# Attention tail split between ScalarE, GpSimd and VectorE, and more probability copies on VectorE

### Which function is being tuned?

```python
def softmax_f32(s):
    return jax.nn.softmax(s.astype(jnp.float32), axis=-1)

def attend_ctx(q, k, v, scale):
    s = jnp.einsum('bqgrd,bkgd->bgrqk', q, k) * scale
    p = softmax_f32(s).astype(v.dtype)
    o = jnp.einsum('bgrqk,bkgv->bqgrv', p, v)
    return o.reshape(o.shape[0], o.shape[1], -1)
...
    p = softmax_f32(jnp.concatenate([s_nb, s_cx], axis=-1))
    p_nb = p[..., :kr * GRID_W].reshape(B, H, rows, GRID_W, kr, GRID_W).astype(v.dtype)
    p_cx = p[..., kr * GRID_W:].astype(v.dtype)
    o = (jnp.einsum('bhrqkw,brkwhd->brqhd', p_nb, v_band)
         + jnp.einsum('bhrqk,bkhd->brqhd', p_cx, v_ctx))
```

### Which lines change?

`OUT` becomes two buffers of 128 columns, taken in turn by units. VectorE copies only the reciprocals' 128 columns to the new `ROW` and multiplies the values by them straight out of PSUM; the bank is given back when that product is done. The subtractions into `F_lo` move from VectorE to GpSimd, whose additions of the mask and whose DMA issues are put between them. In units of 256 keys the only transposed group, and in units of 640 keys the second group, are copied by VectorE instead of ScalarE. TensorE waits for the last `F_lo` before the branches of the merge.

```diff
--- before.py
+++ after.py
@@ -70,7 +70,7 @@
 adab_loaded eps_set cb_silu mod_acc mod_fold sq_sum x_head x_reloaded x_spilled out_stored
 sq sq_pair ss y0 newton f_zero norm_u norm_hi norm_lo
 in_raw y_sq in_zn in_hi in_lo rope_shuf rope_step kr_copy nv_copy nv_tr nv_store tok_copy
-scores s_cross s_tab s_top s_max s_exp s_rinv s_tr s_pt s_pu s_pv s_out s_mul s_hi s_lo
+scores s_cross s_tab s_top s_max s_exp s_rinv s_tr s_pt s_pu s_pv s_row s_out s_hi s_lo
 sg_u sg_act sg_sq sg_y0 sg_step sg_vn sg_mix sg_add sg_o sg_hi sg_lo
 br_copy gate_sig gate_mul gate_add y_hi y_lo out_add
 up_lin up_tap up_conv up_act up_mul up_hi up_lo down_add""".split()
@@ -164,7 +164,7 @@
 
 def on_dve(x, g):
 
-    return x.kind != "na" and g == 1
+    return g == {2 * T // P: 1, 10: 1, 8: None, 4: 0}[2 * x.n // P]
 
 
 def copies_before(us, u, dve):
@@ -271,7 +271,7 @@
     us = units(l)
     n, g, tables = len(us), groups_before(us, len(us)), sum(x.table is not None for x in us)
     return dict(scores=n, s_max=n, s_exp=2 * n, s_rinv=n, s_tr=g, s_pt=copies_before(us, n, False),
-                s_pu=copies_before(us, n, True), s_pv=n, s_out=n, s_mul=n, s_hi=stores_before(us, n),
+                s_pu=copies_before(us, n, True), s_pv=n, s_row=n, s_out=n, s_hi=stores_before(us, n),
                 s_lo=stores_before(us, n), s_tab=2 * tables, s_top=tables)
 
 
@@ -348,7 +348,8 @@
         TMA = TM[:, :, :].rearrange("p a t -> p (a t)")
         PB = [[XY[:, 3840 + T * i:3840 + T * (i + 1)] for i in range(2)], [XY[:, 5376:5376 + T], TM[:, 4, :]]]
         PT = [TMA[:, 2 * T * i:2 * T * (i + 1)] for i in range(2)]
-        OUT, OUT_R = XY[:, 3584:3840], XY[:, 3712:3840]
+        OUT = [XY[:, 3584 + P * i:3584 + P * (i + 1)] for i in range(2)]
+        ROW = SGX[:, NAW:NAW + P]
         SQ, TT = [TM[:, 0, :], TM[:, 1, :]], TM[:, 4, :]
         NY0, NRT = TM[:, 2, :], TM[:, 3, :]
         NU = [SQ[0], SQ[1], NY0]
@@ -576,7 +577,7 @@
             pool.dma_start(PAR[:, :], par[0]).then_inc(S["par_loaded"], 16)
             pool.wait_ge(S["scale_acc"], 2 * KT)
             pool.dma_start(ROPE[:, :, :], rope_in).then_inc(S["rope_loaded"], 16)
-            units_done = 0
+            units_done = stores_done = 0
             for l in range(DEPTH):
                 p0 = PHASES * l
                 wait(pool, "mask_step", NHEAD * l)
@@ -598,21 +599,38 @@
                 pool.wait_ge(S["rope_loaded"], 16)
                 rotate(l)
 
-                pool.wait_ge(S["sg_lo"], 2 * (l + 1))
-                pool.wait_ge(S["s_pv"], units_done + units_until("mla", l))
-                pool.dma_start(TAB, bias_na[l]).then_inc(S["bias_loaded"], 16)
-                pool.dma_start(MASK, mask_na).then_inc(S["mask_loaded"], 16)
-                pool.wait_ge(S["bias_loaded"], 16 * (l + 1))
-                pool.wait_ge(S["mask_loaded"], 16 * (l + 1))
-                for h in range(NHEAD):
-                    if l == DEPTH - 1:
-                        pool.wait_ge(S["scores"], units_done + units_until("gs", l) - 2 + h)
-                    nc.gpsimd.tensor_tensor(TAB[:, h, :], TAB[:, h, :], MASK, ALU.add).then_inc(S["mask_step"], 1)
-                pool.wait_ge(S["s_pv"], units_done + units_until("gs", l))
-                pool.dma_start(CB[0], cb_in[0]).then_inc(cb_loaded[0], 16)
-                if l < DEPTH - 1:
-                    pool.dma_start(CB[1], cb_in[1]).then_inc(cb_loaded[1], 16)
-                units_done += len(units(l))
+                us = units(l)
+
+                def store_lo(u):
+                    pool.wait_ge(S["s_hi"], stores_done + stores_before(us, u + 1))
+                    for n, ((lo, x), (hi, _)) in enumerate(zip(f_pairs(F_lo, us[u], OUT[u % 2]),
+                                                               f_pairs(F_hi, us[u], OUT[u % 2]))):
+                        wait(pool, "s_lo", stores_done + stores_before(us, u) + n)
+                        nc.gpsimd.tensor_tensor(lo, x, hi.bitcast(F32), ALU.subtract).then_inc(S["s_lo"], 1)
+
+                pool.wait_ge(S["rope_step"], 3 * done_rope[0])
+                last_mla, last_gs = units_until("mla", l) - 1, units_until("gs", l) - 1
+                for u in range(len(us)):
+                    store_lo(u)
+                    if u == last_mla - 1:
+                        pool.wait_ge(S["sg_lo"], 2 * (l + 1))
+                        pool.wait_ge(S["s_pv"], units_done + last_mla + 1)
+                        pool.dma_start(TAB, bias_na[l]).then_inc(S["bias_loaded"], 16)
+                        pool.dma_start(MASK, mask_na).then_inc(S["mask_loaded"], 16)
+                    h = u - last_mla - 2
+                    if 0 <= h < NHEAD:
+                        pool.wait_ge(S["bias_loaded"], 16 * (l + 1))
+                        pool.wait_ge(S["mask_loaded"], 16 * (l + 1))
+                        pool.wait_ge(S["s_lo"], stores_done + stores_before(us, u + 1))
+                        nc.gpsimd.tensor_tensor(TAB[:, h, :], TAB[:, h, :], MASK, ALU.add).then_inc(S["mask_step"], 1)
+                        pool.wait_ge(S["mask_step"], NHEAD * l + h + 1)
+                    if u == last_gs:
+                        pool.wait_ge(S["s_pv"], units_done + last_gs + 1)
+                        pool.dma_start(CB[0], cb_in[0]).then_inc(cb_loaded[0], 16)
+                        if l < DEPTH - 1:
+                            pool.dma_start(CB[1], cb_in[1]).then_inc(cb_loaded[1], 16)
+                units_done += len(us)
+                stores_done += stores_before(us, len(us))
                 begin(pool, p0 + PH_MERGE, "pe", "act", "dve")
                 modulation(l)
 
@@ -1026,6 +1044,7 @@
                             for r in range(2):
                                 gate(i, u, r, b + r)
                             begin(pe, ph, "act", "dve")
+                            pe.wait_ge(S["s_lo"], base["s_lo"])
                             branches(i, u, b + 2)
                             for r in range(2, NBR):
                                 gate(i, u, r, b + r + 1)
@@ -1340,8 +1359,8 @@
                        accum_out=SM[:, 40 + e:41 + e]).then_inc(S["s_exp"], 1)
 
                 def store_hi(u):
-                    act.wait_ge(S["s_mul"], base["s_mul"] + u + 1)
-                    for o, x in f_pairs(F_hi, us[u], OUT[:, 0:P]):
+                    act.wait_ge(S["s_out"], base["s_out"] + u + 1)
+                    for o, x in f_pairs(F_hi, us[u], OUT[u % 2]):
                         op(o, x, ACT.Copy).then_inc(S["s_hi"], 1)
 
                 def copy_pt(u, g):
@@ -1359,9 +1378,11 @@
                         exp(u + 1, 0)
                         exp(u + 1, 1)
                         store_hi(u - 2)
+                        if not on_dve(us[u], 0):
+                            copy_pt(u, 0)
+                        continue
+                    if not on_dve(us[u], 0):
                         copy_pt(u, 0)
-                        continue
-                    copy_pt(u, 0)
                     later = us[u].kind != "na"
                     if u >= 2 and not later:
                         store_hi(u - 2)
@@ -1876,30 +1897,21 @@
                 def scaled(u):
                     b = bank(6 + turns.index(("out", u, 0)) % 2)
                     dve.wait_ge(S["s_pv"], base["s_pv"] + u + 1)
-                    wait(dve, "s_lo", base["s_lo"] + stores_before(us, u))
-                    nc.vector.tensor_copy(OUT, b[:, 0:2 * P]).then_inc(S["s_out"], 1)
-                    dve.wait_ge(S["s_out"], base["s_out"] + u + 1)
-                    tt(OUT[:, 0:P], OUT[:, 0:P], OUT_R, ALU.mult).then_inc(S["s_mul"], 1)
-
-                def store_lo(u):
-                    dve.wait_ge(S["s_hi"], base["s_hi"] + stores_before(us, u + 1))
-                    for (lo, x), (hi, _) in zip(f_pairs(F_lo, us[u], OUT[:, 0:P]),
-                                                f_pairs(F_hi, us[u], OUT[:, 0:P])):
-                        sub(lo, x, hi).then_inc(S["s_lo"], 1)
+                    wait(dve, "s_out", base["s_out"] + u)
+                    nc.vector.tensor_copy(ROW, b[:, P:2 * P]).then_inc(S["s_row"], 1)
+                    wait(dve, "s_lo", base["s_lo"] + stores_before(us, u - 1) if u >= 2 else 0)
+                    dve.wait_ge(S["s_row"], base["s_row"] + u + 1)
+                    tt(OUT[u % 2], b[:, 0:P], ROW, ALU.mult).then_inc(S["s_out"], 1)
 
                 maximum(0)
                 maximum(1)
                 for u in range(len(us)):
                     inverse(u)
-                    if len(us[u].groups) > 1 and on_dve(us[u], 1):
-                        copy_pt(u, 1)
-                    later = us[u].kind != "na"
-                    if u >= 2 and not later:
-                        store_lo(u - 2)
+                    for g in range(len(us[u].groups)):
+                        if on_dve(us[u], g):
+                            copy_pt(u, g)
                     if u + 2 < len(us):
                         maximum(u + 2)
-                    if u >= 2 and later:
```

(3 more changed lines are left out.)

### Where does the old version spend its time?

The page is one execution under the profiler, slowest core; times in us unless marked ns, Lnnn a source line. Parts: engine busy times, 40 slices in busy tenths (PEclk is TensorE's granted clock), DMA queues, the critical chain, the costliest instruction groups (busy, mean ns, idle before and its releaser), DMA issues.

```text
span 2313.4 us, 35175 instructions
## 1 busy us (share of the span) xinstructions
PE 2239.5 (97%) x12942; PEld 1877.1 (81%) x12942; DVE 1345.0 (58%) x1962; ACT 936.9 (40%) x1385; POOL 156.5 (7%) x169
## 2 busy tenths in 40 slices
PE   6999999999999999999999999999999999999999
PEld 4888666888888888888888877777788887888887
DVE  7655676566667465435524567656655566545454
ACT  4554666422223343213312346555643344424332
POOL 0213010000001000000000002210100000000000
PEclk8999999999999999999999999999999999999999
DMA  7121010344445211111111131211055552222223
GB/s 292 55 65 64 29 41 20 128 146 136 143 133 175 68 55 63 64 64 64 64 64 60 59 130 64 73 57 58 17 175 174 166 188 74 99 98 94 99 92 118
DMA packets 58785, 221.26 MB, mean 96 GB/s; under 512 B 6752, under 2 KB 6752, under 8 KB 57904
## 3 DMA queue, kind: packets, MB, share of 16 engines
q1 hardware_dynamic: 44496, 160.46, 21.0%
q0 software_dynamic: 14176, 59.26, 7.7%
HBM read 214.45 MB, written 5.24 MB: 95 GB/s over the span
## 4 chain that ended last, share of the span: by engine, by line
PE 87%; DVE 7%; ACT 3%; issue 2%; DMA 1%; SPq 0%; DVEq 0%; ACTq 0%
PE PS L634 84%; PE PS L964 2%; DVE SM L1846 1%; DVE TM L1568 1%; ACT W_hi L1141 1%; DVE F_lo L1565 1%; DMA FA<-w_mod 1%; DVE XY L1568 1%; ACT TM L1141 1%; ACT XY L1141 1%; DVE W_lo L1565 1%; DVE H_lo L1568 0%; DVE XY L1880 0%; DVE PS L1857 0%; ACT H_hi L1141 0%
## 5 line engine op out<-in xcount | busy, mean ns | idle before, releaser
L634 PE MATMUL PS<-H_hi,W_hi 128*128 128x512 f32 (+1 forms) x2256 | 804.9, 357 | 16.2 <-DVE H_lo L1568 5.6
L634 PE MATMUL PS<-H_lo,W_hi 128*128 128x512 f32 (+1 forms) x2256 | 793.1, 352 | 0.0
L634 PE MATMUL PS<-H_hi,W_lo 128*128 128x512 f32 (+1 forms) x2256 | 792.0, 351 | 0.0
L1565 DVE TENSOR_TENSOR W_lo<-W_st,W_hi 128x1024 fp32r<-128x1024 f32 x278 | 344.8, 1241 | 532.9 <-ACT W_hi L1141 531.6
L1141 ACT ACTIVATE W_hi<-W_st 128x1024 fp32r<-128x1024 f32 x278 | 293.7, 1057 | 828.5 <-PE PS L634 827.9
L634 PEld LDWEIGHTS PS<-H_hi,W_hi 128*128 128x128 f32 x2256 | 426.9, 189 | 87.6 <-issue 20.6
L634 PEld LDWEIGHTS PS<-H_lo,W_hi 128*128 128x128 f32 x2256 | 427.1, 189 | 59.0 <-issue 2.6
L634 PEld LDWEIGHTS PS<-H_hi,W_lo 128*128 128x128 f32 x2256 | 426.6, 189 | 57.6
L634 PE MATMUL PS<-F_hi,W_hi 128*128 128x512 f32 (+1 forms) x968 | 342.2, 354 | 9.7 <-DVE XY L1568 3.1
L634 PE MATMUL PS<-F_lo,W_hi 128*128 128x512 f32 (+1 forms) x968 | 340.2, 351 | 0.0
L634 PE MATMUL PS<-F_hi,W_lo 128*128 128x512 f32 (+1 forms) x968 | 339.3, 351 | 0.0
(11 more groups left out here) (133 smaller groups left out, 2014.3 us busy)
## 6 DMA issues: line engine op xcount, KB each, us to landing
W_st<-w_all SPq DMA_DIRECT2D x278, 512.0 KB, 3.5
RA<-w_mod POOLq DMA_DIRECT2D x40, 512.0 KB, 3.7
TM<-w_mod POOLq DMA_DIRECT2D x40, 512.0 KB, 3.7
FA<-w_ada SPq DMA_DIRECT2D x8, 512.0 KB, 15.7
XY<-bias_na POOLq DMA_DIRECT2D x2, 1792.0 KB, 8.1
XY<-x_in SPq DMA_DIRECT2D x4, 768.0 KB, 12.2
x_spill<-XY POOLq DMA_DIRECT2D x1, 3072.0 KB, 10.4
RA<-w_mod SPq DMA_DIRECT2D x5, 512.0 KB, 9.6
```

The source lines that it names most:

```text
L634: return nc.tensor.matmul(o, lhsT, rhs, start=start, stop=stop)
L1565: return nc.vector.tensor_tensor(o, a, b, f)
```

### How long did it take before?

| what | value |
|---|---|
| median of 3 executions | 2314.81 us (2312.54 to 2315.44) |
| the profiled execution | 2315.09 us, its span 2313.4 us |
| TensorE matmuls busy | 2239.5 us, 97% of the span |
| VectorE, ScalarE, GpSimd busy | 1345.0, 936.9, 156.5 us |
| chain that ended last | PE 87%, DVE 7%, ACT 3%, issue 2%, DMA 1% |

### Faster or slower?

Change in run time: +0.18%.

The kernel after took 2318.05 us (median of 20; 2315.29 to 2321.24), the kernel before, run beside it, 2314.22 us (2310.41 to 2315.44). The ratio is 1.0018, with a 95% interval of 1.0012 to 1.0024: slower by about 4 us, where about 6 us faster had been forecast. The profiled execution had a span of 2315.2 us.

The account below looks back on a forecast made before the run. TensorE was taken to bound the attention, with 22 us idle to win; 4 us gained in the first layer and 2 us in the second made 6 us, so 2308.8 us, range 2302.5 to 2315.5 us.

Parts of the forecast that it names:

- TensorE bounds the attention and has 22 us of idle time to give: Attention of both layers: TensorE busy 133.6 of 148 us and 132.4 of 140 us, leaving 14.4 + 7.6 us idle.
- The estimate of 0.3 to 0.5 us for a low part on GpSimd: Attention units on GpSimd: a 128-column low part, by proportion from 2.1 us for 896 columns, with room to spare.
- removing VectorE's subtractions brings the release of the bank forward: Attention units: VectorE loses one or two 385 ns subtractions, often just ahead of the output bank's release; 4 us taken in layer one.
- some 0.2 us of each unit's gain: Output bank's release: short copy and product, about 0.6 us instead of 425 ns, give this much back per unit.
- VectorE takes the short units' copy for about what it saves by the subtractions: Short attention units: ScalarE's copy moves to VectorE at 689 ns for 512 columns, about equal to the subtractions saved.
- could rise a little if the gaps close: First layer's attention: mean granted clock of 0.98 might rise; no time was given for it.
- The way to end slower: Attention units: later bank release and VectorE's copies delaying maxima, 0.15 us in 60 units and more, about 2324 us; slower: 0.09.

### Why was the prediction wrong?

The kernel took 2318.05 us beside 2314.22 us before, where 2308.8 us had been forecast. The main cause: the change holds three parts, of which one gained 10 us and two lost about 7 us each. The low parts (the subtractions into `F_lo`) on GpSimd alone, with the bank still given back by one copy, took 2302.6 us where the kernel before took 2313.7 (ratio 0.9956). Making the product straight out of PSUM, which gives the bank back only after two instructions, added 0.31% to that (ratio 0.9987), and the copies of transposed blocks moved to VectorE another 0.31% (ratio 1.0018). In us of the kernel before, by the ratios: -10.2 + 7.2 + 7.2 = +4.2. The intervals of the ratios reach 0.06 to 0.14% (1.4 to 3.2 us) to either side; the signs are clear, since the three do not overlap.

- **That TensorE bounds the attention and has 22 us of idle time to give** was right. The low parts' move won 10 us, about half of that, of which at most some 3 us came from a higher granted clock. The estimate of 0.3 to 0.5 us for a low part on GpSimd held too: 0.45 and 0.48 us on average for the two shapes.
- **That removing VectorE's subtractions brings the release of the bank forward** was right and undersized: 4 us taken in the first layer, where with this part alone the layer's attention went from 154.6 to 144.8 us.
- **That the longer release gives back "some 0.2 us of each unit's gain"** is the step that failed first. The size was only a little low (0.54 us became 0.80 us from the start of the transposes that hide it, 0.26 us more), but it was set against a gain at the same place, and most units have no such gain: before, TensorE had waited for the bank only 18 times in 60 units. In 29 of the 60 VectorE had been idle before the copy, waiting for TensorE, so that taking work off VectorE cannot bring this copy forward. There one copy of 425 ns hid behind 0.66 us of transposes; copy, gap and product do not. TensorE's waits for the bank became 38 instead of 18 and 19.3 us instead of 9.9. With the one copy put back alone in the kernel after, the time fell by 10 us, to 2306.9 us. In a kernel without the other parts the longer release cost 7 us (2321.0 us beside 2313.7).
- **That VectorE takes the short units' copy for about what it saves by the subtractions** is the second failed step. It compared loads and left out the position. The copy was put ahead of the next maximum; VectorE waited for the transposes and copied them while the maximum's input was ready, and in one unit the maximum so began 1.06 us later. VectorE's output copy, which gives the bank back, stands behind that maximum. With the copies moved and nothing else changed, the time rose by 11 us (2325.1 us beside 2313.7), TensorE's waits for the bank in the first layer rose from 6.7 to 12.3 us, and the clock, granted at half speed in two stretches of some 3.4 us before, was so in five. With the 256-key copies put back on ScalarE, in the kernel with the low parts on GpSimd and the one copy giving the bank back, the time fell from 0.9975 to 0.9951 of the kernel before; the 640-key copies, kept in both, cost nothing that can be measured. What the copies cost depends on the rest: 11 us alone, 7 us beside the low parts' move and the longer release, 4 us beside the low parts' move only. That the order is the reason is argued from the timelines; no run changed the order alone.
- **The clock, which "could rise a little if the gaps close"**, was counted at nothing in the sum. It rose with the low parts' move and fell with the added copies, so it enlarged both the gain and the second loss. With the low parts' move in place the longer release left it as it was (0.9970 without, 0.9972 with it), so its 7 us are not the clock's.
- **The way to end slower**, a later release and delayed maxima at 0.15 us a unit for 2324 us, named both mechanisms and had a chance of only 0.09. The measured 2318 us is their sum less the gain of 10 us, which that way left out; that it fell between the forecast and this way's 2324 us says nothing for either sum.

### What carries over to other kernels?

When a buffer is shared in turns, the time from its last write to its release is what counts, not the busy time of the engine that reads it: two short instructions with a gap are longer than one wide copy that takes everything out, even if their total work is less. An engine that idles just before an instruction gains nothing there from losing other work; look at what ended that idle time before crediting it. When work moves to another engine's queue, ask what stands behind it there and whether that was ready earlier: an engine that takes its instructions in program order and waits for late input delays everything behind it, even at a busy share of 57% as VectorE's here.

### What did the runs show of the hardware?

VectorE instructions that read only SBUF can stand still while GpSimd works. In the kernel before, GpSimd adds the mask in four instructions of 2.1 us, back to back:

```profile
320.11 8.39 POOL L610 TENSOR_TENSOR XY<-XY,SGX 128x896 f32<-128x896 f32 x4 [8.51 <-DMA SGX<-mask_na]
320.23 2.11 DVE L1565 TENSOR_TENSOR XY<-XY 128x128 f32<-128x128 f32 x1
...
323.53 3.01 DVE L1565 TENSOR_TENSOR F_lo<-XY,F_hi 64x128 fp32r<-64x128 f32 x2
326.64 0.42 DVE L1880 COPY XY<-PS 128x256 f32<-128x256 f32 x1
327.10 1.54 DVE L1565 TENSOR_TENSOR XY<-XY 128x128 f32<-128x128 f32 x1
```

The product, 292 ns elsewhere, took 2.11 and 1.54 us, and each time ended with a GpSimd instruction (322.3 and 328.6 us, where GpSimd's ended at about 322.2 and 328.5); the copy out of PSUM kept its 0.42 us. The Trainium skill, page "GPSIMD Engine Reference", section "Key points", says that GpSimd shares its SBUF interfaces with VectorE and contends with instructions that have two SBUF inputs; this trace agrees, and shows that the wait can last until the GpSimd instruction ends. In the kernel after, the product reads PSUM and SBUF and took 292 ns in all 60 units. Another instruction was held in the second layer instead: the negation of two maxima, with one SBUF operand of 2 columns, took 1.83 us instead of 0.17 us beside an addition of the mask, and held up the release behind it:

```profile
1633.69 2.08 POOL L625 TENSOR_TENSOR XY<-XY,SGX 128x896 f32<-128x896 f32 x1 [0.17 <-POOL F_lo L609]
...
1633.97 1.83 DVE L1881 TENSOR_SCALAR SM<-SM 128x2 f32<-128x2 f32 x1
...
1636.53 0.41 PE L982 MATMUL PS<-MT,XY 128*128 128x128 f32 x2 [1.46 <-DVE XY L1586]
```

This is TensorE's longest wait of that layer (1.5 us, 0.7 us before); the kernels with the low parts on GpSimd all have one of 1.5 us there. How much such stops cost or spared in all, no run here separates.

Splitting a copy costs its fixed part again. Out of PSUM, 128 columns took 289 to 291 ns, 256 took 425 ns and 512 took 689 to 691 ns, so that 128 columns more cost about 135 ns and an instruction about 155 ns by itself (both worked out from these times); between the copy and the product that reads it lay another 0.11 us. The Trainium skill, page "VectorE: DVE Perf Modes", section on the TRN2 errata, gives (N + 151) / 0.96 ns for an fp32 tensor_tensor add on N columns, and these copies out of PSUM agree with it to 2 ns, though they are another operation.
